# A hybrid encoder step on eight cores: the second input slice handled in chunks, the first weights' later parts issued from ScalarE

## The diff under test

- Slice 1 is split, subtracted and multiplied in the three token chunks, as slice 0 was; slice 0 is multiplied for `k0` in all three chunks first, and then for `v0`. The filler matmuls between the first and the second chunk of slice 0 go from 9 to 7.
- ScalarE issues the transfers of the `MID` and `REST` parts of `k0` and `v0`, between its own copies; the slices stay on SyncE, where slice 0's far tokens now go ahead of `v0`'s head, and the other slices follow one another.
- The `REST` copies and subtractions are interleaved with slices 2 to 4. Squares are made and added one slice later, and the first addition (squares of slices 0 and 1) moves from GpSimd to VectorE.
- `spread` runs after the first query block in place of before it; ScalarE's first guess of the root (`norms.guess`) comes after the copies of the `ka` and `va` weights.

```diff
--- before.py
+++ after.py
@@ -72,7 +72,8 @@
 RING = [b for b in BLOCKS if b not in EXTRA]
 OUTS_FIRST = (0, 2, 4, 6)
 LN_EXP, SIGMOID = 6, 2
-WARM = 9
+WARM = 7
+SPLIT_SLICES = 2
 GATES_FIRST = (0, 2, 4)
 W_IN = [b for b in BLOCKS if b[0] in "kvqz" and b[:2] not in ("kc", "vc")]
 
@@ -323,7 +324,7 @@
         w_hi_done, w_lo_done = mk.sem("w_hi_done"), mk.sem("w_lo_done")
         head_hi, head_lo, mid_hi, mid_lo = ({b: mk.sem(f"{part}_{b}") for b in ("k0", "v0")}
                                             for part in ("head_hi", "head_lo", "mid_hi", "mid_lo"))
-        first_hi, first_lo = mk.sem("first_hi"), mk.sem("first_lo")
+        part_hi, part_lo = ([mk.sem(f"part_{part}{k}") for k in range(SPLIT_SLICES)] for part in ("hi", "lo"))
         block_used = mk.sem("block_used")
 
         warm_clear = mk.sem("warm_clear")
@@ -443,6 +444,9 @@
 
         prob_b = prob[:].rearrange("p (m k) -> p m k", m=2)
 
+        def load_part(eng, b, part, sem):
+            eng.dma_start(block(b)[:, part, :], w_in[W_IN.index(b)].rearrange("p (k c) -> p k c", k=KT)[:, part, :]).then_inc(sem, 16)
+
         program = ctx.enter_context(nc.Block())
 
         @program.sync
@@ -459,22 +463,13 @@
             def load_x(k):
                 sp.dma_start(x_raw[k], xT[:, k, :]).then_inc(x_in[k], 16)
 
-            def load_part(b, part, sem):
-                sp.dma_start(block(b)[:, part, :], sources[b].rearrange("p (k c) -> p k c", k=KT)[:, part, :]).then_inc(sem, 16)
-
-
-            load_part("k0", HEAD, head_in["k0"])
+            load_part(sp, "k0", HEAD, head_in["k0"])
             sp.dma_start(gain[:], gains).then_inc(gain_in, 16)
             sp.dma_start(x_raw[0][:, 0:NEAR], xT[:, 0, 0:NEAR]).then_inc(near_in, 16)
-            load_part("v0", HEAD, head_in["v0"])
             sp.dma_start(x_raw[0][:, FAR], xT[:, 0, FAR]).then_inc(x_in[0], 16)
-            load_x(1)
-            load_part("k0", MID, mid_in["k0"])
-            load_part("v0", MID, mid_in["v0"])
-            load_x(2)
-            load_x(3)
-            load_part("k0", REST, block_in[slot_of("k0")])
-            load_part("v0", REST, block_in[slot_of("v0")])
+            load_part(sp, "v0", HEAD, head_in["v0"])
+            for k in range(1, 4):
+                load_x(k)
             for k in range(4, KT):
                 load_x(k)
             sp.dma_start(consts_sb[:], consts).then_inc(consts_in, 16)
@@ -834,18 +829,23 @@
 
             pe.wait_ge(warm_clear, 1)
             keep_warm(12)
-            for n in range(3):
-                pe.wait_ge(first_hi, n + 1)
-                pe.wait_ge(first_lo, n + 1)
-                for b in ("k0", "v0"):
+            for b in ("k0", "v0"):
+                for n in range(3):
+                    pe.wait_ge(part_hi[0], n + 1)
+                    pe.wait_ge(part_lo[0], n + 1)
                     if n == 0:
                         pe.wait_ge(head_lo[b], 1)
                     all_tokens(b, 0, [n])
-                if n == 0:
-                    keep_warm(WARM)
-            for k in range(1, KT):
-                pe.wait_ge(x_hi_done, k)
-                pe.wait_ge(x_lo_done, k)
+                    if b == "k0" and n == 0:
+                        keep_warm(WARM)
+            for n in range(3):
+                pe.wait_ge(part_hi[1], n + 1)
+                pe.wait_ge(part_lo[1], n + 1)
+                for b in ("k0", "v0"):
+                    all_tokens(b, 1, [n])
+            for k in range(SPLIT_SLICES, KT):
+                pe.wait_ge(x_hi_done, k - SPLIT_SLICES + 1)
+                pe.wait_ge(x_lo_done, k - SPLIT_SLICES + 1)
                 for b in ("k0", "v0"):
                     if k == MID.start:
                         pe.wait_ge(mid_lo[b], 1)
@@ -854,13 +854,14 @@
                     last = all_tokens(b, k)
                     if k == KT - 1:
                         last.then_inc(wide.full(b), 1)
-            pe.wait_ge(added, KT)
-            pe.wait_ge(consts_in, 16)
-            for n, (first, size) in enumerate(CHUNKS):
-                spread(f"r{n}", slice(first, first + size))
+            def spread_all():
+                pe.wait_ge(added, KT)
+                pe.wait_ge(consts_in, 16)
+                for n, (first, size) in enumerate(CHUNKS):
+                    spread(f"r{n}", slice(first, first + size))
 
             pe.wait_ge(x_g_done, KT)
-            own_blocks("qb", "qb")
+            own_blocks("qb", "qb", [(0, spread_all)])
             wide.free(pe, "kva")
             for n, b in enumerate(("ka", "va")):
                 pe.wait_ge(w_lo_done, SPLIT[b] + 1)
@@ -951,8 +952,9 @@
                 act.wait_ge(*arrived)
                 act.activation(w_hi[SPLIT[b]][:, part, :], block(b)[:, part, :], ACT.Copy).then_inc(done, 1)
 
-            def x_high_part(columns):
-                act.activation(x_hi[:, 0, columns], x_raw[0][:, columns], ACT.Copy, scale=g_pre[:, 0:1]).then_inc(first_hi, 1)
+            def x_high_part(k, n):
+                columns = CHUNK_COLUMNS[n]
+                act.activation(x_hi[:, k, columns], x_raw[k][:, columns], ACT.Copy, scale=g_pre[:, k:k + 1]).then_inc(part_hi[k], 1)
 
             def x_high(k):
                 act.wait_ge(x_in[k], 16)
@@ -1063,31 +1065,36 @@
             part_high("k0", HEAD, (head_in["k0"], 16), head_hi["k0"])
             act.wait_ge(gain_in, 16)
             act.wait_ge(near_in, 16)
-            x_high_part(CHUNK_COLUMNS[0])
+            x_high_part(0, 0)
+            load_part(act, "k0", MID, mid_in["k0"])
+            load_part(act, "v0", MID, mid_in["v0"])
+            act.wait_ge(x_in[0], 16)
+            x_high_part(0, 1)
+            x_high_part(0, 2)
             part_high("v0", HEAD, (head_in["v0"], 16), head_hi["v0"])
-            act.wait_ge(x_in[0], 16)
-            x_high_part(CHUNK_COLUMNS[1])
-            x_high_part(CHUNK_COLUMNS[2])
-            x_high(1)
+            act.wait_ge(x_in[1], 16)
+            for n in range(3):
+                x_high_part(1, n)
+            load_part(act, "k0", REST, block_in[slot_of("k0")])
+            load_part(act, "v0", REST, block_in[slot_of("v0")])
             part_high("k0", MID, (mid_in["k0"], 16), mid_hi["k0"])
             part_high("v0", MID, (mid_in["v0"], 16), mid_hi["v0"])
             x_high(2)
             square(0)
+            part_high("k0", REST, (block_in[slot_of("k0")], 16), w_hi_done)
             x_high(3)
-            square(1)
-            part_high("k0", REST, (block_in[slot_of("k0")], 16), w_hi_done)
             part_high("v0", REST, (block_in[slot_of("v0")], 16), w_hi_done)
             for k in range(4, KT):
                 x_high(k)
-                square(k - 2)
-            square(KT - 2)
-            square(KT - 1)
+                square(k - 3)
+            for k in range(KT - 3, KT):
+                square(k)
             act.wait_ge(x_g_done, KT)
             take_raw("k0", k_near[:, 0, :], far_of(k_far[0]))
-            norms.guess(act)
             take_raw("v0", vT[:, 0:NEAR], far(vT))
             high("ka")
             high("va")
+            norms.guess(act)
             high("k1")
             act.wait_ge(lam_dve, 2)
             act.activation(exps[:], dots[:], ACT.Exp).then_inc(lam_act, 1)
@@ -1219,9 +1226,6 @@
             for k in range(KT):
                 pool.wait_ge(x_in[k], 16)
                 pool.tensor_scalar(x_g[:, k, :], x_raw[k][:, OWN], g_pre[:, k:k + 1], None, ALU.mult).then_inc(x_g_done, 1)
-                if k == 3:
-                    pool.wait_ge(squared, 2)
-                    pool.tensor_tensor(total, squares[0], squares[1], ALU.add).then_inc(added, 2)
 
             low("ka")
             low("va")
@@ -1260,7 +1264,7 @@
                                                 in1=x_hi[:, k, part].bitcast(F32), op0=ALU.mult, op1=ALU.subtract)
 
             def x_low(k):
-                dve.wait_ge(x_hi_done, k)
+                dve.wait_ge(x_hi_done, k - SPLIT_SLICES + 1)
                 x_low_part(k, slice(0, TOK)).then_inc(x_lo_done, 1)
 
             def part_low(b, part, split, done):
@@ -1272,8 +1276,11 @@
             def add(k):
 
                 dve.wait_ge(squared, k + 1)
-                dve.wait_ge(added, k)
-                dve.tensor_tensor(total, total, squares[k % 2], ALU.add).then_inc(added, 1)
+                if k == 1:
+                    dve.tensor_tensor(total, squares[0], squares[1], ALU.add).then_inc(added, 2)
+                else:
+                    dve.wait_ge(added, k)
+                    dve.tensor_tensor(total, total, squares[k % 2], ALU.add).then_inc(added, 1)
 
             def take_queries(to, unit, name):
                 wait_used(dve, f"{name}3")
@@ -1400,20 +1407,22 @@
             dve.memset(eps_sb[:], EPS).then_inc(terms, 1)
             dve.memset(sub_eps_sb[:], SUB_EPS).then_inc(terms, 1)
             part_low("k0", HEAD, (head_hi["k0"], 1), head_lo["k0"])
-            for n, columns in enumerate(CHUNK_COLUMNS):
-                dve.wait_ge(first_hi, n + 1)
```

(18 more changed lines are left out.)

## What the kernel has to compute

```python
h = rms_norm(x, pre_norm_g)
qa, ka, va, za, qb, kb, vb, zb = split(h @ w_in)      # x: 1024 prompt rows + 8 x 16 sample rows, 1024 features
oA = sliding_window_attention(qa, ka, va, sinks)      # 8 heads, 2 key heads, ALiBi
oB = differential_attention(qb, kb, vb, lambda)       # 4 heads, two softmax maps each, ALiBi
mix = concat(oA * silu(za), oB * silu(zb)) @ w_out
x = x + rms_norm(mix, post_norm_g)
x = x + sigmoid(x @ w_gate) * rms_norm(p @ w_ple, ple_norm_g)
```

## Where the time went without the edit

| what | before |
|---|---|
| median of 3 runs | 224.71 us (224.43 to 225.09) |
| the profiled execution, its own time | 224.65 us |
| its span, on the slowest core (core 5) | 222.8 us |
| spans of the eight cores | 220.6 to 222.8 us |
| TensorE busy | 215.3 us (97%) |
| VectorE, ScalarE, GpSimd busy | 110.7, 80.2, 61.3 us |
| granted TensorE clock, mean of each core | 0.998 to 1.000 |
| traffic | 35.66 MB, mean 160 GB/s |

### Its profile

How to read it: one execution, slowest core, us unless ns; L and a number is a source line. 1 busy time by engine, 2 the same in 40 slices (tenths; PEclk the granted TensorE clock), 3 DMA queues, 4 the chain that set the end, 5 groups by cost and what they waited for, 6 DMA issues and landing times.

```text
span 222.8 us, 3868 instructions; the slowest of 8 cores (220.6 to 222.8 us)
## 1 busy us (share of the span) xinstructions
PE 215.3 (97%) x1581; PEld 198.7 (89%) x1581; DVE 110.7 (50%) x211; ACT 80.2 (36%) x161; POOL 61.3 (28%) x45
## 2 busy tenths in 40 slices
PE   8879899999999999999999999999999999999994
PEld 2569898999979998979989979997999979999994
DVE  1258994897158041447211048945412942138183
ACT  3479944602142105136430027311221541225051
POOL 2337930499218003906604004500000000020000
PEclk9999999999999999999999999999999999999999
DMA  5999985593587400020602056233594079993002
GB/s 101 201 360 282 343 225 206 164 305 127 196 295 238 186 0 1 3 94 7 210 0 85 10 153 228 80 124 107 170 326 139 32 226 313 293 330 135 0 22 84
DMA packets 15010, 35.66 MB, mean 160 GB/s; under 512 B 2816, under 2 KB 7168, under 8 KB 14864
## 3 DMA queue, kind: packets, MB, share of 16 engines
q1 hardware_dynamic: 14992, 35.41, 50.1%
HBM read 34.08 MB, written 1.44 MB: 159 GB/s over the span
## 4 chain that ended last, share of the span: by engine, by line
PE 88%; DMA 4%; ACT 3%; SPq 2%; POOL 1%; issue 0%; DVE 0%; POOLq 0%
PE wide L533 13%; PE wide L534 13%; PE wide L535 13%; PE bank L559 7%; PE wide L802 7%; PE wide L559 7%; PE wide L825 4%; DMA x_first<-xT 4%; PE wide L616 3%; PE bank L639 3%; PE wide L814 3%; PE bank L595 2%; PE wide L776 2%; PE bank L628 2%; ACT x_hi L959 1%; ACT early L963 1%
## 5 line engine op out<-in xcount | busy, mean ns | idle before, releaser
L533 PE MATMUL wide<-x_hi,w_hi 128*128 128x384 f32 (+1 forms) x208 | 68.8, 331 | 3.0 <-DVE x_lo L1259 0.9
L534 PE MATMUL wide<-x_lo,w_hi 128*128 128x384 f32 (+1 forms) x208 | 66.3, 319 | 0.0
L535 PE MATMUL wide<-x_hi,w_lo 128*128 128x384 f32 (+1 forms) x208 | 66.1, 318 | 0.0
L533 PEld LDWEIGHTS wide<-x_hi,w_hi 128*128 128x128 f32 x208 | 39.1, 188 | 6.6 <-issue 3.0
L534 PEld LDWEIGHTS wide<-x_lo,w_hi 128*128 128x128 f32 x208 | 39.2, 188 | 0.0
L535 PEld LDWEIGHTS wide<-x_hi,w_lo 128*128 128x128 f32 x208 | 39.1, 188 | 0.0
L1191 POOL TENSOR_TENSOR w_lo<-w_raw,w_hi 128x1024 fp32r<-128x1024 f32 x8 | 20.6, 2575 | 36.7 <-ACT w_hi L948 36.5
L559 PEld LDWEIGHTS bank<-x_gained,w_raw 128*128 128x128 f32 x128 | 16.3, 190 | 1.8 <-issue 1.5
L559 PE MATMUL bank<-x_gained,w_raw 128*128 128x144 f32 x128 | 17.3, 288 | 0.0
L1253 POOL TENSOR_TENSOR tail<-tail 128x288 f32<-128x288 f32 x2 | 1.6, 794 | 54.8 <-ACT tail L1032 54.8
L559 PEld LDWEIGHTS wide<-x_gained,w_raw 128*128 128x128 f32 x128 | 15.9, 190 | 0.3
(11 more groups left out here) (214 smaller groups left out, 328.5 us busy)
## 6 DMA issues: line engine op xcount, KB each, us to landing
w_raw<-w_in SPq DMA_DIRECT2D x24, 512.0 KB, 5.4
w_raw<-w_out SPq DMA_DIRECT2D x6, 512.0 KB, 9.0
w_raw<-w_gate SPq DMA_DIRECT2D x6, 512.0 KB, 8.2
w_raw<-kb_cache SPq DMA_DIRECT2D x4, 512.0 KB, 4.6
w_raw<-vb_cache SPq DMA_DIRECT2D x4, 512.0 KB, 5.4
x_first<-xT SPq DMA_DIRECT2D x2, 520.0 KB, 8.5
x_middle<-xT SPq DMA_DIRECT2D x2, 520.0 KB, 11.4
early<-xT SPq DMA_DIRECT2D x2, 520.0 KB, 13.1
```

Source lines behind the costliest of these rows:

```text
L533: pe.matmul(out, hi, x_hi[:, k, columns], start=start, stop=False)
L534: pe.matmul(out, hi, x_lo[:, k, columns], start=False, stop=False)
L535: return pe.matmul(out, lo, x_hi[:, k, columns], start=False, stop=stop)
```

## Timing with the edit

Run time went up by 11.6%.

| what | before | after |
|---|---|---|
| median | 224.66 us (224.43 to 225.09) | 250.71 us (250.14 to 251.07) |
| after to before | | 1.1156 (1.1119 to 1.1193) |
| the profiled execution: its own time, its span | 224.65, 222.8 us | 250.83, 249.0 us |
| spans of the eight cores | 220.6 to 222.8 us | 245.1 to 249.0 us |
| granted TensorE clock, mean of each core | 0.998 to 1.000 | 0.862 to 0.870 |

26 us slower. A pair of neighbouring cores falls to a granted clock of 0.81 now and then in the kernel before too (4 of 72 pairs in 18 executions on the chip of the experiments; the four executions with such a pair took 243.8 to 244.3 us), and no such execution is among the times of before here.

The account below looks back on a forecast made before the run. The prediction took TensorE to bound the kernel; slice 1's gain was to turn into a wait ahead of slice 2, and slice 4's wait to give back 0.77 us. Sum: 0.8 us less, 223.9 us, range 222.5 to 225.3.

Parts of the forecast that it names:

- TensorE bounds the kernel, and its waits in the first stage are what can be won: TensorE busy 39.97 of 40 us from 60 to 100 us; first-stage waits before slices 1, 2 and 4, 2.09 us in all.
- 0.8 had been summed: Whole kernel: 0.8 us less, 223.9 us, with 0.77 us given back by the wait before slice 4.
- Slice 1 in chunks and an earlier subtraction for `REST` take away the waits before slices 1 and 4: First stage: slice 1 ends up to 1.5 us earlier; slice 4 is ready in time, giving back 0.77 us.
- Slice 2 starts at 16.8 us again, as the same bytes have to land before it in both orders: Start of slice 2: unchanged at 16.8 us, so time gained at slice 1 turns into a wait ahead of slice 2.
- The way to the other side: late parts, about 1 us at slices 2 and 3 each, 225.9 us: Slices 2 and 3: held behind late MID and REST, about 1 us lost each, 225.9 us; slower had 0.19.
- The range ended at 225.3 us: Whole kernel's time: forecast range of 222.5 to 225.3 us around 223.9 us.

## Looking back

### Why the prediction was wrong

The main cause: issued by ScalarE, the `MID` parts of the first weights landed at 16.0 and 17.7 us in the profiled core and held slice 2 back until 20.6 us; the pause in TensorE's real work, followed by slices 2 to 7 without a break, then let most pairs of cores fall to a granted clock of 0.81 for about 160 us. With the loads alone moved to ScalarE the kernel took 249.7 to 250.5 us, and with nothing but a wait ahead of slice 2 put into the kernel before, 250.6 to 251.7. With the loads alone put back it took 223.6 to 223.8 us in the executions in which no pair fell (before: 224.7, after: 250.7). A pair still fell in 4 of its 7 executions (4 of 28 pairs, against 3 of 32 in the kernel before, run alongside), and these took 243.7 to 244.3 us; of the change no execution was without one.

The prediction's steps, one by one:

- **TensorE bounds the kernel, and its waits in the first stage are what can be won.** Right: with the loads back on SyncE, chunked slice 1, the new order of the subtractions and the late sums together gave 0.9948 (0.9924 to 0.9972) of the time before, 1.2 us less, where 0.8 had been summed. Which of the three gave how much wasn't tried.
- **Slice 1 in chunks and an earlier subtraction for `REST` take away the waits before slices 1 and 4.** Right: with the loads back no core waited there (0.90 and 0.77 us before). The two subtractions of `REST` took 0.69 and 0.68 us in one core of that kernel, where they had taken 3.27 together beside GpSimd's addition; whether the addition alone had slowed them wasn't tried. Part of the time came back as a wait ahead of slice 2 (1.0 to 1.7 us on four cores) or slice 3 (0.7 to 1.1 on three).
- **Slice 2 starts at 16.8 us again, as the same bytes have to land before it in both orders.** This step failed. The bytes needed are the same, but the bytes served with them are not: with two queues, slices that nobody needed yet were moved beside `MID`. In the profiled core slice 2 landed at 12.7 us, 1.3 earlier than before, slice 3 at 15.6, and `MID` after both; ScalarE's queue had 14% of the bytes between 5 and 17.5 us. `MID` was issued at 5.0 us in place of 3.5 and took 11.7 us to land in place of 8.0. On SyncE alone the order of need had been the order of landing. With the loads back on SyncE slice 2 started at 16.55 us in a core of that kernel, close to the 16.8 that the prediction had put down for the other order.
- **The way to the other side: late parts, about 1 us at slices 2 and 3 each, 225.9 us.** The mechanism of the late parts was named, but its size was off, and what it set off was missing. The wait ahead of slice 2 was 2.7 to 6.1 us, and the late start with the clock held up (the wait filled with matmuls on real data) cost 3.8 us (1.0169 of 224.8 us), that filler included. And the clock wasn't in the sum at all: a core at 0.81 takes about 20.8 us longer than one at 1.00 in the same execution (241.7 and 241.8 against 220.4 to 221.5 us). 3.8 and 20.8 make 24.6 of the 26.0 us. The matmuls at 0.50 behind the wait come on top: with the wait filled with zeros, where no core in the profile was at 0.50, the kernel took 248.9 us, 1.8 less than the change. The three prices come from different kernels, so their sum is an estimate.
- **The range ended at 225.3 us.** No term and no rival in it stood for the clock; the profile before showed 0.998 to 1.000 on every core.

What brings the 0.81, by what was varied. Pairs of cores with that clock: before 4 of 72; the change 11 of 16; a wait put into the kernel before ahead of slice 2, all loads as they were, 9 of 16; the wait filled with matmuls on zeros, so that TensorE is busy and the clock stays at 1.00 up to slice 2, 10 of 16; the wait filled with matmuls on real data 1 of 24; all real work begun at about 20 us behind zeros 24 of 32. So neither the idle time nor the fall to 0.50 is needed, and the late hour of the slices isn't enough. What fits all of these is the step from no real products into real products without a break. That it is the zeros, and not the type or the weight loads of that filler (bf16, loads busy for 2.08 of 5 us, against fp32 and 5.00), isn't shown: a filler of the same form with other values wasn't tried. Why the kernel before may begin its real work at 6.8 us and is mostly spared isn't settled: there the work comes in with short waits between the slices, and a start broken by waits, with nothing else changed, wasn't tried.

The Trainium skill, "TensorE: Matmul & The Clock Gate", Part 1 ("The HAM clock gate"), describes a peak-current limiter that takes a whole die to 13/16 of the clock while several of its cores run dense matmuls, and that operands of zeros don't set off. The level agrees (0.81), and so does that the clock stayed at 1.00 while TensorE multiplied zeros (6 to 18 us with all real work begun late). Four things differ, and there the traces decide: real matmuls ahead of slice 2 lowered the odds (1 of 24 pairs, against 11 of 16), neighbouring cores fall in pairs (2 and 3 at a mean clock of 0.87 and 0.88, 0 and 1 at 1.00, in one execution of the kernel with the loads put back), eight cores of dense matmuls mostly keep 1.00 to the end (68 of 72 pairs before the change), and the stretch ends at 175 or 191 us with TensorE still busy.

### What to carry to other kernels

Ahead of the first full stretch of matmuls, keep what is needed first in one queue, in the order of need: a second queue shares the transfer engines with all that the first has lined up, and its small packets get few bytes (here 30% of the packets and 14% of the bytes). Price a new pause in TensorE's work ahead of a dense stretch with the clock as well as the wait: here some 4 us of lateness brought some 20 us of a lower clock with it, and a filler of zeros kept TensorE busy without helping (10 of 16 pairs fell). Before a difference of over 10% is put down to work or waits, read the granted clock of every core, window by window.

### What the runs showed of the hardware that wasn't expected

- A granted clock of 0.81 comes to neighbouring cores together and stays for 158 to 164 us in the profiled executions (16 to 175 us in one kernel, 32 to 191 us in another), with TensorE busy in it and behind it; it costs a core of this kernel about 20.8 us. It can last longer or come again: in one execution with all real work begun late, four cores had a mean clock of 0.82 to 0.83 and took 265 to 267 us.
- What TensorE multiplied before a dense stretch changes the odds: at nearly the same busy time (4.94 and 5.00 of 5 us) and the same clock of 1.00, 10 of 16 pairs fell behind bf16 zeros and 1 of 24 behind real fp32 data.
- The two `MID` parts of 128 KB took 11.7 us (median) to land on a second queue, against 8.0 us in the middle of the one queue; issued at 5 us, they landed behind slices 2 and 3, of 520 KB each, in the profiled core.
